# Eleventh ring slot out, one pair of each unit's rows summed on VectorE: expert retrieval in a decoder block

### What does this kernel compute?

```python
def token_block(args):
    xb, ib, gb = args
    ue = u_tab[ib]
    act = jax.nn.gelu(jnp.einsum('thkd,td->thk', ue, xb)) * gb
    ve = v_tab[ib]
    return jnp.einsum('thk,thkd->td', act, ve)
```

### What was edited?

In tiles 0 to 3, rows 6 and 7 of every unit (the fourth pair) no longer go through a diagonal and TensorE. VectorE multiplies gelu by gate for the pair and adds each v, scaled, to a buffer `own` of 128x1024 floats in SBUF, one row after the other; TensorE adds that buffer into the tile's PSUM banks once, at the tile's end. The buffer stands in the space of the eleventh slot, so the ring has ten slots up to row 528, and from there on ten and two, twelve as before. The waits of GpSimd for a free slot, of the diagonals and of the tile's last step count the rows of each kind.

```diff
-RING = 11
-EXTRA = 1
-WIDE_FROM = 496
+RING = 10
+EXTRA = 2
+WIDE_FROM = 528
...
+VECTOR_BATCH = 3
+VECTOR_UNTIL = UNIT_ROWS // 2
+def on_vector(n):
+    return n < VECTOR_UNTIL and n % TOPK // BATCH == VECTOR_BATCH
...
-    wide = [A_PAR + C_SINK]
+    m.own = at("own", [P, D], A_OWN)
+    wide = [A_OWN, A_PAR + C_SINK]
...
+                        pool.wait_ge(sum_added, GT)
+                    elif n >= RING and LAST_USER[n] is not None and on_vector(LAST_USER[n]):
+                        pool.wait_ge(own_free, by_vector(LAST_USER[n]))
                     elif n >= RING and LAST_USER[n] is not None:
-                        pool.wait_ge(row_free, LAST_USER[n] + 1)
+                        pool.wait_ge(row_free, by_tensor(LAST_USER[n]))
...
                 for k in slots:
                     n = i * TOPK + k
-                    pe.wait_ge(diag_ready, n + 1)
+                    if on_vector(n):
+                        continue
+                    d = by_tensor(n)
+                    pe.wait_ge(diag_ready, d)
...
+                if h == PH - 1 and t < GT:
+                    pe.wait_ge(sum_ready, t + 1)
+                    for c in range(2):
+                        last = pe.matmul(y[t % 2][:, c, :], ident, mem.own[:, c * GROUP:(c + 1) * GROUP],
+                                         start=False, stop=False, skip_group_check=True)
+                    last.then_inc(sum_added, 1)
...
                 dve.wait_ge(gelu_ready, i * BATCHES + (b + 1))
+                if on_vector(i * TOPK + b * BATCH):
+                    sum_rows(i, b)
+                    return
...
+            def sum_rows(i, b):
+
+                t, h = divmod(i, PH)
+                cols = slice(b * BATCH, (b + 1) * BATCH)
+                if h == 0 and t > 0:
+                    dve.wait_ge(sum_added, t)
+                step(dve.tensor_tensor(mem.coef[:], mem.gelu[:, i % 2, cols], mem.gate[:, i % INDEXES, cols], ALU.mult))
+                for k in range(b * BATCH, (b + 1) * BATCH):
+                    n = i * TOPK + k
+                    v = rows[SLOT_OF[n]][:, D:]
+                    c = mem.coef[:, k % BATCH:k % BATCH + 1]
+                    if h == 0 and k == BATCH * VECTOR_BATCH:
+                        dve.tensor_scalar(mem.own, v, c, None, ALU.mult).then_inc(own_free, 1)
+                    else:
+                        dve.scalar_tensor_tensor(out=mem.own, in0=v, scalar=c, in1=mem.own, op0=ALU.mult, op1=ALU.add).then_inc(own_free, 1)
+                    dve.wait_ge(own_free, by_vector(n))
+                if h == PH - 1:
+                    dve.sem_inc(sum_ready, 1)
```

More of the change, by code:

```diff
@@ L127, with by_tensor, by_vector @@
 SLOT_OF = ring_slots()
+VECTOR_BATCH = 3
+VECTOR_UNTIL = UNIT_ROWS // 2
+def on_vector(n):
+    return n < VECTOR_UNTIL and n % TOPK // BATCH == VECTOR_BATCH
+def by_tensor(n):
+    return sum(not on_vector(m) for m in range(n + 1))
+def by_vector(n):
+    return sum(on_vector(m) for m in range(n + 1))
 LAST_USER = [max([m for m in range(max(0, n - RING - EXTRA), n) if SLOT_OF[m] == SLOT_OF[n]], default=None) for n in range(UNIT_ROWS)]
@@ L201 @@
 A_RING = A_DIAG + DIAGS * P
-A_LATE = A_RING + RING * 2 * D
+A_OWN = A_RING + RING * 2 * D
+A_LATE = A_OWN + 2 * D
 def shared_memory(nc, ctx):
@@ L295, in shared_memory @@
     m.gelu = sb("gelu", [P, 2, TOPK])
+    m.coef = sb("coef", [P, BATCH])
     late_small = sb("late_small", [P, 56])
@@ L472, in build @@
         out_stored = sem("out_stored")
+        own_free = sem("own_free")
+        sum_ready = sem("sum_ready")
+        sum_added = sem("sum_added")
         mixw_in = sem("mixw_in")
@@ L1194, in add_rows @@
                     n = i * TOPK + k
-                    pe.wait_ge(diag_ready, n + 1)
+                    if on_vector(n):
+                        continue
+                    d = by_tensor(n)
+                    pe.wait_ge(diag_ready, d)
                     for c in range(2):
-                        last = pe.matmul(y[i // PH % 2][:, c, :], mem.diag[:, n % DIAGS, :],
+                        last = pe.matmul(y[i // PH % 2][:, c, :], mem.diag[:, (d - 1) % DIAGS, :],
                                          rows[SLOT_OF[n]][:, D + c * GROUP:D + (c + 1) * GROUP],
@@ L1427, in finish @@
             def finish(t):
-                act.wait_ge(row_free, (t + 1) * PH * TOPK)
+                act.wait_ge(row_free, by_tensor((t + 1) * PH * TOPK - 1))
+                if t < GT:
+                    act.wait_ge(sum_added, t + 1)
                 if t < TILES - 1:
@@ L1683, in diagonals @@
                 dve.wait_ge(gelu_ready, i * BATCHES + (b + 1))
+                if on_vector(i * TOPK + b * BATCH):
+                    sum_rows(i, b)
+                    return
                 for k in range(b * BATCH, (b + 1) * BATCH):
                     n = i * TOPK + k
-                    if n >= DIAGS:
-                        dve.wait_ge(row_free, n - DIAGS + 1)
-                    dve.tensor_scalar(mem.diag[:, n % DIAGS, :], ident, mem.gelu[:, i % 2, k:k + 1],
+                    d = by_tensor(n)
+                    if d > DIAGS:
+                        dve.wait_ge(row_free, d - DIAGS)
+                    dve.tensor_scalar(mem.diag[:, (d - 1) % DIAGS, :], ident, mem.gelu[:, i % 2, k:k + 1],
                                       mem.gate[:, i % INDEXES, k:k + 1], ALU.mult, ALU.mult).then_inc(diag_ready, 1)
+            def sum_rows(i, b):
[15 more added lines that the diff above has]
+                    dve.sem_inc(sum_ready, 1)
             def finish(t):
```

### What did one profiled run look like?

One profiled execution on the slowest core, in us unless ns is written; L12 is line 12 of the kernel. 1 busy time (PEld: TensorE's weight loads), 2 busy tenths in 40 slices (PEclk: granted clock), 3 DMA queues, 4 the chain that ended last, 5 costly groups with the idle time before them and its releaser, 6 DMA issues.

```text
span 3182.4 us, 24433 instructions
## 1 busy us (share of the span) xinstructions
PE 2822.3 (89%) x7566; PEld 1350.6 (42%) x7566; DVE 2287.0 (72%) x5635; ACT 587.4 (18%) x1125; POOL 1317.3 (41%) x1074
## 2 busy tenths in 40 slices
PE   8999899989999999899898999997777777777777
PEld 6777444434444444444344444433232322233222
DVE  1455476777688888887776777777777777777775
ACT  3321211131133233111112111111111111111110
POOL 3324143343344344433433344444444444444442
PEclk9999899999999999999999999999999999999999
DMA  4214599999999999999999999999999999999996
GB/s 149 80 61 146 214 421 421 403 418 410 400 385 419 419 413 415 419 417 400 417 357 415 415 412 421 413 405 421 422 421 421 422 421 422 411 417 414 422 414 283
DMA packets 189459, 1191.67 MB, mean 374 GB/s; under 512 B 20360, under 2 KB 29840, under 8 KB 56080
## 3 DMA queue, kind: packets, MB, share of 16 engines
q0 software_dynamic: 147456, 1073.81, 81.7%
q1 hardware_dynamic: 41872, 116.30, 9.8%
HBM read 1169.05 MB, written 20.98 MB: 374 GB/s over the span
## 4 chain that ended last, share of the span: by engine, by line
PE 52%; DMA 26%; DVE 14%; issue 5%; POOL 2%; ACT 1%; DVEq 0%; SPq 0%; ACTq 0%; POOLq 0%
PE banks L1197 28%; DMA row<-in_experts,index 25%; PE banks L867 6%; PE banks L1099 5%; DVE row L1807 3%; POOL row L818 2%; PE banks L924 2%; PE banks L926 2%; PE banks L925 2%; PE banks L1111 2%; PE banks L1121 2%; DVE diag L1688 1%; PE banks L1094 1%; DMA late_gates<-late_gates 1%; PE banks L880 1%
## 5 line engine op out<-in xcount | busy, mean ns | idle before, releaser
L1197 PE MATMUL banks<-row,diag 128*128 128x512 f32 x4096 | 1892.3, 614 | 325.3 <-DVE diag L1688 325.2
L818 POOL DMA_INDIRECT row<-in_experts,index x1024 | 1205.0, 1177 | 1623.2 <-PE banks L1197 1502.2
L1807 DVE CUSTOM_DVE_ANT_0 row<-row,hcur 128x1024 f32<-128x1024 f32 x1024 | 1232.8, 1224 | 544.5 <-DMA row<-in_experts,index 518.2
L1197 PEld LDWEIGHTS banks<-row,diag 128*128 128x128 f32 x4096 | 777.7, 195 | 1399.4 <-issue 867.2
L1425 ACT ACTIVATE gelu<-dots 128x2 f32<-128x2 f32 x512 | 104.2, 203 | 2073.6 <-DVE dots L1807 2073.2
L1688 DVE TENSOR_SCALAR diag<-params,gelu,gate 128x128 f32<-128x128 f32 x1024 | 307.2, 344 | 1.8 <-ACT gelu L1425 1.5
L867 PE MATMUL banks<-h2T,wq 128*128 128x512 f32 x512 | 225.2, 598 | 1.1 <-ACT h2T L1258 1.1
L799 POOL TENSOR_TENSOR w_low<-stage,w_high 128x1024 fp32r<-128x1024 f32 x46 | 112.1, 2437 | 207.9 <-ACT w_high L1251 207.9
L1099 PE MATMUL banks<-late_hT,late_stage 128*128 128x512 f32 x400 | 175.8, 592 | 0.1
L867 PEld LDWEIGHTS banks<-h2T,wq 128*128 128x128 f32 x512 | 98.2, 192 | 124.7 <-issue 123.2
L1425 ACT ACT_TABLE_LOAD x101 | 129.6, 1283 | 1.8
(11 more groups left out here) (239 smaller groups left out, 1899.0 us busy)
## 6 DMA issues: line engine op xcount, KB each, us to landing
stage<-in_weights SPq DMA_DIRECT2D x38, 512.0 KB, 3.5
late_stage<-in_weights SPq DMA_DIRECT2D x38, 512.0 KB, 7.8
wq<-in_w_query SPq DMA_DIRECT2D x16, 1024.0 KB, 8.9
row<-in_experts,index POOLq DMA_INDIRECT x1024, 17.1
stage<-in_w_out SPq DMA_DIRECT2D x8, 512.0 KB, 3.8
xt<-merged_branches SPq DMA_DIRECT2D x8, 512.0 KB, 12.5
hcur<-h SPq DMA_DIRECT2D x8, 512.0 KB, 8.7
late_x<-in_x SPq DMA_DIRECT2D x8, 512.0 KB, 30.9
```

The costliest lines, as they stand in the source:

```text
L818: pool.indirect_dma_start(out=rows[s], out_offset=None, in_=experts_in, in_offset=bass.IndirectOffsetOnAxis(ap=mem.index[:, i % INDEXES, k ...
L1197: last = pe.matmul(y[i // PH % 2][:, c, :], mem.diag[:, n % DIAGS, :], rows[SLOT_OF[n]][:, D + c * GROUP:D + (c + 1) * GROUP], start=False ...
L1807: last = dve.tensor_tensor_reduce(out=u, in0=u, in1=hcur[:, t % 2, :], scale=1.0, scalar=0.0, op0=ALU.mult, op1=ALU.add, accum_out=mem.dot ...
```

### How long did it take before?

| what | before |
|---|---|
| median of 3 runs | 3185.64 us (3183.54 to 3187.08) |
| the profiled execution's own time | 3184.24 us |
| its span in the profile | 3182.4 us |
| TensorE busy | 2822.3 us (89%) |
| VectorE busy | 2287.0 us (72%) |
| GpSimd busy | 1317.3 us (41%) |
| ScalarE busy | 587.4 us (18%) |
| indirect DMA queue | 1073.81 MB, 81.7% of 16 engines' span |

### What was predicted before the run?

The prediction took the row stream to bind soon once TensorE was relieved: stretch gains with a ceiling near 46 us, under half left after the lost slot, about 19 us. It forecast 3167 us, range 3145 to 3194.

### Did it help?

The kernel now needs 0.79% more time.

The change makes the kernel slower: 3212.09 us (median of 4 runs, 3205.2 to 3215.58) against 3184.75 us, a ratio of 1.0079 with a 95% interval of 1.0067 to 1.0092. One figure in the description of the kernel above is a slip: there are 64 units (eight tiles of eight heads), not 128; tiles 0 to 3 are units 0 to 31, with 512 rows, as the sums have it.

A forecast was written before the change was run, and what follows sets the result against it.

The forecast's parts named there:

- The stream of rows binds: Tiles 0 to 3: the expert-row stream soon binds, so the gain can't be the full 110 us.
- 110 us less work on TensorE: Tiles 0 to 3: 64 of 512 rows leave TensorE, at 1.72 us for one row's four products.
- the ceiling: Stretches from 500 to 2100 us: raising each one's stream rate to 421 GB/s would gain at most near 46 us.
- VectorE has room for 60 us more: Tiles 0 to 3: VectorE gains about 60 us in 1500, which fits with little idle time left.
- The price of one slot of eleven: Ring in tiles 0 to 3: ten slots starve the stream behind TensorE's bursts, leaving under half of 46 us, about 19.
- Twelve slots before as after from 2100 us on: From 2100 us on: the stream alone sets the pace with unchanged slots, so nothing can be won.
- the sum: Whole kernel: stretch gains with a ceiling near 46 us, under half of it left, about 19 us.
- The way to the other side: Tiles 0 to 3: ten slots run dry when the oldest row is held, losing 1% of 1500 us; 3200 us; slower 0.23.

### Why was the prediction wrong?

The main cause of the outcome is the ring slot that the change gives up, together with the later row from which the ring is widened. With the ring of the changed kernel alone, and every row still on TensorE, the kernel took 3214.9 us, 1.0095 of the 3184.0 us of before: 31 us more. With the vector passes and TensorE's relief but the ring left as it was, and the 64 rows left out of the output, it took 3177.2 us, 7 us less. Together that makes 24 us; the change measured 27, with an interval of 21 to 29.

- The stream of rows binds, so 110 us less work on TensorE can't bring 110 us, and the ceiling is near 46 us. The first half was right. Freed of the 64 rows, with nothing in their place and eleven slots kept, the kernel took 3174.9 us: 9 us gained. The ceiling was mis-sized. It held each stretch's GB/s against the 421 of the second half. But from 900 to 1500 us the DMA engines were already as busy (share 1.01 to 1.02) at 411 to 415 GB/s as they are at 421 (share 1.01), since these stretches carry other transfers, which move fewer bytes for the same engine time (383 GB/s at full share against 410 of the rows, from 760 to 1770 us). Counted by the share, the same stretches leave about 15 us (an estimate: two hundredths of 200 us at 700, four at 1500, one each at 1780 and 1900). With the 64 rows gone, the stretch from 760 to 1770 us went from a share of 1.00 to 1.01, and from 406 to 412 GB/s. From 400 to 760 us it fell from 416 to 412.
- VectorE has room for 60 us more. Right: the pass took 1285 ns, and the vector passes and the relief together (3177.2 us) were within 2.3 us of the relief alone (3174.9 us).
- The price of one slot of eleven leaves under half of the ceiling, 19 us of gain. This is the step that turned the sign: the price had no term of its own, and it measured 31 us, of which about 12 are the later widening (next point). It was judged by an average: a row lands 13.3 us after issue and one is issued every 2.8 us, so some four are in flight with ten slots. The average says nothing of the worst place. In units 0 to 5 and 30 to 37 TensorE makes 32 query products in one piece of 13.7 us and frees no slot; what is in flight when the piece begins must last till the next freed row lands. In unit 1 before the change eight rows were in flight, and the stream held 423 GB/s from 445 to 455 us. After the change six were, and the stream fell to 175 GB/s there (174 with ten slots and no vector sum). That hole is near 5 us in one unit. The idle time of the DMA engines in units 0 to 7 and 30 to 33 comes to 26 us after the change, against 2 before. The changed kernel lost 17.6 us from the start of unit 0 to the start of unit 8, and 13.2 us from unit 30 to unit 34, while it won 7.7 us in between. The Trainium skill says in "Perfetto Trace Analysis", section "Optimization Strategy", that the same gap coming back on the engine that should be saturated can mean that SBUF is short of buffers. These traces agree: the hole comes back in six of the units with query pieces (1, 4, 5 and 30 to 32), and with eleven slots and the same vector passes 7 of the 26 us are left.
- Twelve slots before as after from 2100 us on, so nothing can be won there. Right for that stretch, but what lies ahead of it was left out. The kernel before widens its ring at row 496, the changed one at row 528. Those 32 rows lie in units 31 and 32, which have the query pieces of the second half. With ten slots up to row 528 the stretch from 1810 to 1900 us ran at 382 GB/s, with twelve from row 496 at 416, and the kernel took 3202.4 us in the place of 3214.9: about 12 of the 31 us. No term of the sum had it, though it stands in the diff.
- The way to the other side, that ten slots run dry whenever late products or the vector sums hold the oldest row, for 3200 us, named the right mechanism. It was given too little weight, and its own 3200 us lay outside the range of 3145 to 3194 us. No run shows a part of the vector sums in it.

That the pieces without rows are what makes a slot dear was seen in the transfers themselves. It was also tried by making the two products of a unit apart: the slots were then worth 11 us (3257.0 against 3246.3 us) and not 31. As the split brought a wait of its own and 60 us, it supports the reading and doesn't prove it.

The slot isn't all of it. With ten slots and all rows on TensorE, one profile had the clock of TensorE lowered ahead of the piece of unit 1 (0.70 in the 10 us before it) and a hole of 5.2 us; another, with the same instructions up to there and a clock of 1.00, had 0.6 us. Eleven slots with a clock of 0.83 had 0.2 us. So in this place the hole takes both. Ahead of the piece TensorE had stood idle for 4.4 us in one go in the first of the three profiles and for 3.1 us in the second; what made that difference stays open.

### What carries over to other kernels?

Size a ring by the longest time in which nothing is freed, and not by the mean number in flight: find the longest piece of the consumer that releases no buffer, and count the buffers in flight when it begins. That number, times the time of one transfer, must last through the piece and until the first buffer freed behind it has landed again. Here one slot is 2.5 us of the stream, and the margin in the worst place was smaller than what was taken. Judge what a stream can still gain by the busy share of the DMA engines and not by GB/s alone: at a share of 1.01 this kernel moved 411 GB/s in one stretch and 421 in another. When buffers are traded for work, try each side alone, and read every constant in the diff that says from when on a resource is there: the later widening (about 12 us) cost at least what the relief was worth (9 us).

### What did the runs show of the hardware that was not expected?

Relief on TensorE came with a lower clock. From 400 to 760 us the granted clock was 0.99 before, 0.94 with the fourth pair left out and eleven slots, and 0.93 after the change. The clock has two levels, 1.2 and 2.4 GHz, and the trace has 10, 41 and 51 us of the 360 at the lower one. After the change TensorE was idle for 7 of the 17 us from 408 to 425 us, the last 3.9 us of it in one go up to 425.8 us, and its clock was 0.71 from 425 to 436 us. The sixteen products right before the query piece of unit 1 took 9.90 us, against 7.13 us before; the slots of rows behind them came free that much later. In "TensorE: Matmul & The Clock Gate", Part 1, the Trainium skill says that idleness brings the half-rate clock and sustained work the full one, which these rows agree with. That the slower clock deepens the holes is read from unit 1 in five profiles and from the lower stream rate in the first stretch; no run held the clock fixed.

The same instructions can fall on either side of this. Up to row 495 the two kernels with ten slots and all rows on TensorE, widened to twelve from row 528 and from row 496, are the same program; in one profile units 0 to 7 lost 15.9 us against before with a clock of 0.96 from 400 to 760 us, in the other 6.0 us with 0.99. With ten slots the ring seems to be at the edge of bridging the pieces, so that small shifts decide. The times of the executions hint at it no more than weakly: they spread over 9.7 and 11.5 us for these two kernels, but also over 8.5 us with the fourth pair left out and eleven slots, and over 3.5 to 7.4 us in three sets of the kernel before.
